# First loads, step orders, the clearing at the seam and the gather of further rows rearranged in a fused mixer and mixture-of-experts layer

### What is the reference?

```python
h = rms_norm(x, mix_norm_g)
a_h, a_b, a_c, q, k, v, z, beta, alpha = split(h @ w_in)         # 1024 -> 3592
y_a = group_rms_norm(a_b * causal_dwconv(a_c * a_h, conv_a_w))   # 8 groups of 64
y_b = gated_deltanet(q, k, v, z, beta, alpha)                    # 4 heads of 128, chunks of 64
x = x + concat(y_a, y_b) @ w_out
h = rms_norm(x, ffn_norm_g)
x = x + hier_moe(h)      # best of 4 groups, best 2 of its 8 experts, SwiGLU 1024-512-1024
return rms_norm(x, final_norm_g)
```

### What does the change do?

The first loads are the gain of the first norm and the first block of x; the three loads of the router go behind the input weights. The wait for ten small loads ahead of all is replaced by waits for six, one or three loads where they are used, and the constants of VectorE are made after the first norm. Steps of TURN with several waits are split in two or three, which stand apart in the orders; the second half of a step keeps its work. At the seam xb, xo and half of `stage` are cleared by ScalarE instead of VectorE and POOL. The indices of the further rows are worked out with expert 0 instead of expert 1, and the first two gathers of further rows stand behind the loads of expert 3's weights.

```diff
-A_ORDER = ["X", "G1", "H0", "C0", "G2", "B0", "H1", "S0", "C1", "Q0", "B1", "Q1", "S1", "Q2", "Q3", "Q4", "Q5", "Z0", "Z1", "KN0", "KN1"]
+A_ORDER = ["X", "Xn", "G1", "G1b", "H0", "H0g", "C0", "G2", "M0", "B0", "G3", "H1", "H1s", "S0", "C1", "Q0", "h0", "M1", "B1", "Q1", "h1", "Q1s", "c0", "S1", "c1", "Q2", "h2", "c2", "Q3", "h3", "c3", "Q4", "h4", "c4", "Q5", "h5", "Z0", "c5", "Z1", "Zk", "Zq", "Zv", "Ks", "KN0", "KN1"]
...
     "DVE": """
-        A1.H0 A1.C0 A1.G2 A1.B0 B0.r1 A1.S0 A1.C1 D-1.N0 B0.kt1 B0.r2 D-1.N1 A1.Q0 A1.B1 B0.vt0 B0.r3 D-1.T00 A1.Q1 B0.vt1 A1.S1 B0.r4 D-1.T01 A1.Q2 B0.r5
-        A1.Q3 A1.Q4 D-1.L0 D-1.T10 C0.K0 A1.Q5 C0.K1 D-1.T11 A1.Z0 C0.K2 D-1.L1 C0.K3 D-1.R B1.bg C0.E0 C0.E1 D-1.RK D0.W00 B1.kk D0.W01 B1.qk A2.X D0.W10
-        D0.W11 A2.G1 B1.kt0""",
+        D-1.L0 A1.c1 B0.r5 A1.c2 A1.c3 A1.c4 C0.K0 A1.c5 C0.K1 D-1.T10 D-1.T11 C0.K2 C0.K3 D-1.L1 D-1.R C0.E0 C0.E1 B1.bg D-1.Rg D-1.RK D0.W00 B1.kk D0.W01
+        B1.qk A2.Xn D0.W10 D0.W11 B1.kt0 A2.G1 A2.G1b A2.H0g A2.C0 B1.r1 A2.M0 A2.B0 A2.G3 B1.kt1 B1.r2 D0.N0 A2.S0 A2.C1 A2.M1 B1.vt0 B1.r3 D0.N1 D0.T00
+        A2.B1 D0.T01 B1.vt1 B1.r4 A2.c0 A2.S1""",
...
     "PE": """
-        D-1.W11 B0.n1 B0.b1 B0.kt0 B0.r1 B0.n2 A1.G1 A1.H0 A1.C0 A1.G2 A1.B0 A1.H1 B0.b2 B0.kt1 B0.r2 A1.S0 A1.C1 A1.Q0 B0.n3 A1.B1 B0.b3 A1.Q1 D-1.T00 B0.vt0
-        B0.r3 D-1.T01 B0.n4 B0.b4 B0.vt1 A1.S1 A1.Q2 B0.r4 B0.n5 A1.Q3 B0.r5 D-1.L0 A1.Q4 B0.w0 B0.w1 A1.Q5 D-1.T10 C0.V0 D-1.T11 C0.K0 C0.V1 A1.Z0 C0.K1
-        C0.V2 A1.Z1 C0.K2 A1.KN0 A1.KN1 C0.V3 D-1.L1 C0.K3 C0.E0 B1.bg C0.E1 D-1.RK B1.e0 B1.e1 B1.kk B1.qk D0.W00 D0.W01 A2.X B1.nt D0.W10""",
+        A1.S1 A1.Q2 A1.Q3 B0.r5 A1.Q4 B0.w0 B0.w1 A1.Q5 C0.V0 D-1.T10 A1.Z0 A1.Z1 C0.K0 C0.V1 D-1.T11 C0.K1 C0.V2 C0.K2 C0.V3 A1.KN0 A1.KN1 C0.K3 D-1.L1 C0.E0
+        B1.bg C0.E1 D-1.RK B1.e0 B1.e1 B1.kk D0.W00 D0.W01 D0.W10 B1.qk B1.nt A2.X D0.W11 B1.n1 B1.b1 B1.kt0 B1.r1 B1.n2 B1.b2 A2.G1 A2.H0 A2.C0 A2.G2 A2.B0
+        B1.kt1 A2.H1 B1.r2 B1.n3 B1.b3 A2.S0 A2.C1 B1.vt0 B1.r3 A2.Q0 B1.n4 B1.b4 D0.T00 D0.T01 A2.B1 A2.Q1 B1.vt1 B1.r4 B1.n5 D0.L0""",
...
     def sp_program(e):
+        e.dma_start(out=g1_s[:], in_=g1).then_inc(d_g, 16)
         e.dma_start(out=xs, in_=x_blk[0]).then_inc(d_x, 16)
-        e.dma_start(out=g1_s[:], in_=g1).then_inc(d_small, 16)
...
-        e.dma_start(out=g2c_s[:], in_=g2c).then_inc(d_small, 16)
-        e.dma_start(out=wr_s[:], in_=wr_r).then_inc(d_small, 16)
-        e.dma_start(out=g2bc[:], in_=bass.AP(g2_h, 0, [[0, 128], [1, D]])).then_inc(d_small, 16)
         e.dma_start(out=ab_s[:, 0, :], in_=bass.AP(alog_h, 0, [[0, 128], [1, 4]])).then_inc(d_small, 16)
         e.dma_start(out=ab_s[:, 1, :], in_=bass.AP(dtb_h, 0, [[0, 128], [1, 4]])).then_inc(d_small, 16)
+
+        e.wait_ge(d_w[11], 16)
+        e.dma_start(out=g2c_s[:], in_=g2c).then_inc(d_late, 16)
+        e.dma_start(out=wr_s[:], in_=wr_r).then_inc(d_late, 16)
+        e.dma_start(out=g2bc[:], in_=bass.AP(g2_h, 0, [[0, 128], [1, D]])).then_inc(d_late, 16)
...
     def pool_program(e):
...
-        e.memset(stage, 0.0).then_inc(s_fz, 1)
+        e.memset(xw[:, 0:6144], 0.0).then_inc(s_fz, 1)
...
-        e.wait_ge(s_Td, Td.at(0, "OZ"))
+        e.wait_ge(s_az, 2)
         rows_in(0)
         rows_in(1)
...
         e.wait_ge(s_fz, 1)
+        e.wait_ge(s_az, 3)
         more_weights_in(0)
         rows_in(3)
-        more_rows_in(0)
-        more_rows_in(1)
         for i in range(NE):
...
+            if i == 0:
+                more_rows_in(0)
+                more_rows_in(1)
             results_out(i)
...
     def pe_program(e):
-        e.wait_ge(s_kp, 34)
-        e.wait_ge(s_kd, 11)
-        e.wait_ge(d_wba, 16)
+        e.wait_ge(s_kp, 1)
...
                 elif n == "G1":
+                    if b == 0:
+                        e.wait_ge(s_kp, 34)
+                        e.wait_ge(s_kd, 7)
+                        e.wait_ge(d_wba, 16)
...
     def act_program(e):
-        e.wait_ge(d_small, 16 * 10)
-        e.activation(out=ab_s[:, 0, :], in_=ab_s[:, 0, :], func=AF.Exp).then_inc(s_kd, 1)
-        e.wait_ge(s_kp, 34)
...
                 elif n == "G1":
+                    if b == 0:
+                        e.wait_ge(s_kp, 34)
+                        e.wait_ge(d_small, 16 * 6)
+                        e.activation(out=ab_s[:, 0, :], in_=ab_s[:, 0, :], func=AF.Exp).then_inc(s_ab, 1)
...
+        e.activation(out=f2(xb[:].rearrange("p a b c -> p (a b) c")), in_=ident_f[0:RP, 0:1].to_broadcast([RP, NXB * 2 * D]), func=AF.Copy, scale=0.0).then_inc(s_az, 1)
+        e.activation(out=f2(xo[:]), in_=ident_f[:, 0:1].to_broadcast([128, 2 * D]), func=AF.Copy, scale=0.0).then_inc(s_az, 1)
+        e.activation(out=xw[:, 6144:12288], in_=ident_f[:, 0:1].to_broadcast([128, 6144]), func=AF.Copy, scale=0.0).then_inc(s_az, 1)
         rows_turned(0)
...
     def dve_program(e):
...
-        e.memset(xb[:], 0.0).then_inc(s_Td, 1)
-        e.memset(xo[:], 0.0).then_inc(s_Td, 1)
         e.wait_ge(d_ts, 16)
         e.tensor_copy(out=ts_f[:], in_=ts_i[:]).then_inc(s_Td, 1)
```

More of the change, by code:

```diff
@@ L107 @@
+        D0.W01 A2.Xn B1.n1 B1.b1 A2.G1 B1.n2 A2.H0 A2.H0g A2.C0 A2.G2 B1.b2 D0.W11 A2.G3 A2.H1 A2.H1s D0.N0 A2.S0 B1.n3 A2.C1 D0.N1 B1.b3 A2.Q0 D0.T00 B1.n4
+        D0.T01 B1.b4 A2.Q1 A2.Q1s B1.n5 A2.S1 A2.Q2 A2.Q3 B1.w0 B1.w1 B1.bq A2.Q4 C1.V0 A2.Q5 A2.Z0 A2.Z1 A2.Zk C1.K0""",
     "DVE": """
-        A1.H0 A1.C0 A1.G2 A1.B0 B0.r1 A1.S0 A1.C1 D-1.N0 B0.kt1 B0.r2 D-1.N1 A1.Q0 A1.B1 B0.vt0 B0.r3 D-1.T00 A1.Q1 B0.vt1 A1.S1 B0.r4 D-1.T01 A1.Q2 B0.r5
-        A1.Q3 A1.Q4 D-1.L0 D-1.T10 C0.K0 A1.Q5 C0.K1 D-1.T11 A1.Z0 C0.K2 D-1.L1 C0.K3 D-1.R B1.bg C0.E0 C0.E1 D-1.RK D0.W00 B1.kk D0.W01 B1.qk A2.X D0.W10
@@ L122, in in_order @@
     steps = []
-    for i in range(-2, NB + 3):
+    for i in range(-4, NB + 4):
         for word in TURN[engine].split():
@@ L206, in build @@
     s_kp, s_kd, d_small, d_wba, d_z = sem("s_kp"), sem("s_kd"), sem("d_small"), sem("d_wba"), sem("d_z")
-    d_x = sem("d_x")
+    d_x, d_g, d_late, s_ab = sem("d_x"), sem("d_g"), sem("d_late"), sem("s_ab")
     d_w = [sem("d_w%d" % i) for i in range(14)]
@@ L250, in emptied, with b_bank @@
         return s, c.at(tok[1], name)
+    def b_bank(n):
+        return 3 + (Bp.pos.get(n, 1) - 1) % 4
     def sb(st, name, shape, dt):
@@ L557, in pool_program @@
     def pool_program(e):
+        e.memset(ones_b[:], 1.0).then_inc(s_kp, 1)
         e.memset(zt[:], EMPTY).then_inc(s_kp, 1)
@@ L617, in pool_program @@
                     e.tensor_copy(out=prod[:, 2 * u:2 * u + 2, 0:2], in_=prod[:, 2 * u:2 * u + 2, TB:TB + 2]).then_inc(s_Ag, 1)
-                elif n[0] == "Q":
+                elif n[0] == "Q" and n != "Q1s":
                     i = int(n[1])
@@ L627, in pool_program @@
                     e.tensor_copy(out=raw[:, sl, :, 0:3], in_=halo[:, 2 * i:2 * i + 2, :]).then_inc(s_Ag, 1)
+                elif n[0] == "h":
+                    i = int(n[1])
+                    sl = i % 2
                     e.wait_ge(s_Aa, Aa.at(b, "QE%d" % i))
@@ L644, in pool_program @@
                     e.tensor_tensor(out=GU[:], in0=u64[:, None, :].to_broadcast([128, 8, 64]), in1=t_g[:, par, :, None].to_broadcast([128, 8, 64]), op=ALU.mult).then_inc(s_Bg, 1)
+                elif n == "mb":
+                    e.wait_ge(s_Ad, Ad.at(b, "G"))
                     if b:
@@ L669, in pool_program @@
                     e.tensor_tensor(out=cumm[:], in0=cumm[:], in1=m_kk[:, t, :], op=ALU.add).then_inc(s_Dg, 1)
-                for t in range(2):
-                    for w in range(2):
+            elif st == "D" and n == "SC":
+                for w in range(2):
+                    for t in range(2):
                         e.wait_ge(s_Dd, Dd.at(b, "I%d" % (w + 1)))
@@ L825, in pe_program @@
             elif st == "B":
-                bk = b_bank(b, n)
+                bk = b_bank(n)
                 quads = [(p * 4 + h, p, h, hf) for p in range(2) for h in range(4) for hf in range(2)]
@@ L962, in pe_program @@
                 bk = shared_bank((st, b, n))
+                e.wait_ge(s_Ba, Ba.at(b, "Q21"))
                 e.matmul(ps(bk), lhsT=ones_b[:], rhs=q2[:, j, :], start=True, stop=False)
@@ L984, in pe_program @@
                     t = int(n[1])
+                    if b == 0:
+                        e.wait_ge(s_kd, 10)
                     e.wait_ge(s_Dd, Dd.at(b, "LO%d1" % t))
@@ L1041, in gate_up @@
             e.wait_ge((h_wu if n in PRE_EXPERTS else d_wu)[s], 16 * LOADS[n])
+            if n == 1:
+                e.wait_ge(s_Td, Td.at(0, "IO"))
             if n:
@@ L1108, in pe_program @@
                 turn(i + 1)
+            if i == 0:
+                e.wait_ge(s_Td, Td.at(0, "TOF"))
+                e.wait_ge(s_hm, 1)
+                e.transpose(ps(3, 32, 480), to_f[:], ident_f[0:32, 0:32]).then_inc(s_Tp, 1)
             down(i)
@@ L1159, in act_program @@
             if st == "A":
-                k = USE[(st, b, n)]
```

(130 more changed lines are left out.)

32 lines of the change are left out of this document (12 added, 20 removed), and 2 rows, old and new, of the table Aa.

### What does the profiler show before the change?

One profiled execution on the slowest core, in us unless ns is written; L12 is line 12 of the kernel. 1 busy time (PEld: TensorE's weight loads), 2 busy tenths in 40 slices (PEclk: granted clock), 3 DMA queues, 4 the chain that ended last, 5 costly groups with the idle time before them and its releaser, 6 DMA issues.

```text
span 1515.7 us, 30656 instructions; the slowest of 8 cores (1472.6 to 1515.7 us)
## 1 busy us (share of the span) xinstructions
PE 1131.1 (75%) x10383; PEld 757.8 (50%) x10383; DVE 761.2 (50%) x1518; ACT 767.3 (51%) x1256; POOL 464.3 (31%) x599
## 2 busy tenths in 40 slices
PE   0569898889798878877618358879878879879845
PEld 0447474646556454644316235546645556556511
DVE  0457485757667665764462033434434434434328
ACT  0366666565656546563303044645545545546727
POOL 5032121212213231213154324435434435534100
PEclk9979697969888887977659769989999999999979
DMA  9902344362637384459961979889889889888199
GB/s 156 189 30 43 99 88 108 75 122 62 96 92 120 85 94 102 75 95 166 117 163 34 213 151 227 140 191 231 157 193 202 181 197 183 193 207 155 33 323 330
DMA packets 58615, 216.51 MB, mean 143 GB/s; under 512 B 19862, under 2 KB 20310, under 8 KB 41312
## 3 DMA queue, kind: packets, MB, share of 16 engines
q0 software_dynamic: 34960, 127.01, 50.2%
q1 hardware_dynamic: 23504, 87.53, 17.2%
HBM read 495.72 MB, written 73.16 MB: 375 GB/s over the span
## 4 chain that ended last, share of the span: by engine, by line
PE 42%; DMA 17%; issue 15%; ACT 12%; DVE 11%; POOL 1%; another core or an unknown queue 1%; DVEq 1%; SPq 1%; ACTq 0%; POOLq 0%
DMA xw<-w_exp,widx 11%; PE psum L823 8%; PE psum L1075 6%; PE psum L1057 6%; PE psum L976 4%; PE psum L1039 4%; PE psum L1046 3%; PE psum L1093 2%; DMA ab_s<-dtb 2%; ACT xw L1391 2%; DVE St L1600 2%; DMA w<-Ys_scr 1%; DVE acc L1483 1%; DMA H_scr<-h2b 1%; ACT w L1397 1%
## 5 line engine op out<-in xcount | busy, mean ns | idle before, releaser
L823 PE MATMUL psum<-hT,win 128*128 128x256 bf16 x1792 | 234.3, 292 | 0.0
L1391 ACT CAST xw<-xw 128x2048 bf16<-128x2048 f32 x90 | 167.8, 1897 | 108.2 <-DMA xw<-w_exp,widx 107.8
L823 PEld LDWEIGHTS psum<-hT,win 128*128 128x128 bf16 x1792 | 182.5, 105 | 34.9 <-issue 1.5
L1075 PE MATMUL psum<-xw,xoT 128*128 128x512 bf16 x480 | 122.7, 414 | 72.3 <-ACT xw L1391 72.3
L1764 DVE CAST xw<-xw 128x2048 bf16<-128x2048 f32 x90 | 107.6, 1223 | 89.6 <-DMA xw<-w_exp,widx 89.5
L1057 PE MATMUL psum<-w,hmid 128*96 128x512 bf16 x512 | 118.6, 386 | 7.7 <-DVE hmid L1771 6.3
L1483 DVE SCALAR_TENSOR_TENSOR acc<-raw,dcw_s,acc 128x256 f32<-128x256 f32 x288 | 118.4, 480 | 0.9 <-issue 0.4
L1075 PEld LDWEIGHTS psum<-xw,xoT 128*128 128x128 bf16 x480 | 49.2, 105 | 135.3 <-issue 94.0
L722 POOL DMA_INDIRECT xw<-w_exp,widx x30 | 30.9, 1031 | 221.1 <-ACT osil L1420 126.7
L1039 PE MATMUL psum<-xbT,w 128*128 128x192 bf16 x1024 | 93.6, 252 | 4.8 <-issue 4.8
L1046 PE MATMUL psum<-xbT,w 128*128 128x192 bf16 x1024 | 92.1, 249 | 6.2 <-DMA w<-w_exp 5.7
(11 more groups left out here) (323 smaller groups left out, 2227.8 us busy)
## 6 DMA issues: line engine op xcount, KB each, us to landing
w<-w_exp POOLq DMA_DIRECT2D x66, 1024.0 KB, 15.0
Wb_scr<-w_exp POOLq DMA_DIRECT2D x30, 1024.0 KB, 10.9
w<-Wb_scr SPq DMA_DIRECT2D x30, 1024.0 KB
acc<-x_blk SPq DMA_DIRECT2D x8, 1024.0 KB, 9.0
xt<-x_tok SPq DMA_DIRECT2D x16, 512.0 KB
x_scr<-xt SPq DMA_DIRECT2D x16, 512.0 KB, 2.6
xw<-x_scr SPq DMA_DIRECT2D x16, 512.0 KB
w<-Ys_scr SPq DMA_DIRECT2D x32, 256.0 KB, 7.4
```

The source lines that it names most:

```text
L823: mm = e.matmul(ps(bk, TB, TB * j), lhsT=win[:, i0 + j, kc, :], rhs=hT[:, kc, :], start=(kc == 0), stop=(kc == 7))
L1075: mm = e.matmul(ps(bk), lhsT=xoT[:, kc, :], rhs=w[:, kc, :], start=(kc == 0), stop=(kc == 7))
L1391: e.copy(out=wov[:, 4096 * c + lo:4096 * c + hi], in_=stage[:, 4096 * c + lo:4096 * c + hi]).then_inc(s_cA, 1)
```

### What were the times without the change?

| what | before |
|---|---|
| median of 3 runs | 1515.47 us (1509.33 to 1519.0) |
| time of the profiled execution | 1517.23 us |
| its span, slowest core (core 1) | 1515.7 us |
| spans of the eight cores | 1472.6 to 1515.7 us |
| PE busy | 1131.1 us, 75% |
| DVE / ACT / POOL busy | 761.2 / 767.3 / 464.3 us |
| chain that ended last | PE 42%, DMA 17%, issue 15%, ACT 12%, DVE 11% |
| largest item of the chain | DMA xw<-w_exp,widx, 11% |

### Faster or slower?

New time over old: 0.9858, so faster.

The changed kernel takes 1493.87 us (median of 21 runs) against 1514.94 us before, a ratio of 0.9858 with a 95% interval from 0.9839 to 0.9876: 21 us faster, about half of the 41 us forecast, inside the range. Up to expert 3 the eight cores of that execution agree within 11 us, and core 1 is shown, as before.

A forecast was written before the change was run, and what follows sets the result against it. The prediction took the expert stage as bound by weight transfers and TensorE together, after a dense stage and a seam. It summed 15 + 6 + 16 + 4 = 41 us, so 1474 us, range 1448 to 1500 us.

The forecast's parts named there:

- the expert stage's 16 us: Expert stage: with the gather of further rows behind the weights, transfers start some 20 us sooner, of which 16 us stays.
- Start, 15 us: Kernel start: first norm and constants run earlier, only six small loads awaited; 15 us of 21 us comes back.
- Seam, 6 us: Seam: two clearings ahead of VectorE's index chain go to idle ScalarE, and POOL's halved clearing ends earlier; 6 us.
- Dense stage, 4 us: Dense stage: the new orders meet a TensorE already busy 137.8 of 160 us; 4 us in all.
- The way to the other side: Eight dense blocks: split steps add engine waits, 7 us each, 56 us against 37 us, so 1534 us; slower by over 1%: 0.04.

### Why was the prediction right in direction and half in size?

The main cause of the measured 21 us is the gather of the further rows. Before, POOL stood 20 us at it and the weight loads of expert 3 came after it; now they come first. With that part alone put back in the changed kernel, the kernel took 1512.84 us, a ratio to before of 1.0001 (0.9974 to 1.0028): the whole gain was gone. With that part alone on the kernel before, the one run that counts took 1488.16 us against 1508.81 us for the fastest run of the kernel before. The forecast gave this part 16 us; it brought 19 us by the first comparison and 21 us by the second. Its argument, that the transfers idle while POOL waits and TensorE then starves, is what the profiles show: the time from expert 2's SiLU to expert 3's fell from 58 to 31 us. Expert 2 itself came 11 us later, so that expert 3 starts 16 us sooner.

The step that failed is the adding up. The forecast summed 15 us at the start, 6 us at the seam and 4 us in the dense stage with the expert stage's 16 us, as if each reached the end. As the change stands the first three bring nothing measurable together: that is the ratio of 1.0001 above. Each is there: the second block begins 21 us sooner, the routing ends 44 us sooner. But the gap from there to the first gather of rows grew from 18 to 68 us, and the first gather is issued at 777 us, where it was 775 us. Three things fall together in POOL's order, which the change also rearranged, in lines that the diff doesn't print. The weight casts (30 transfers of 1 MB that convert expert weights during the dense stage) begin at 198 us instead of 138 us, so that 12 of 30 come after 570 us. The six weight loads of experts 0 and 1 come among them, 48 us sooner on core 1. And the token scatters, which write the table that the seam reads back, are issued behind both. POOL waited 32.8 us for the scatters of one block, and the last one took 21.3 us to land. The forecast read the new orders as a matter of the engines and not of the order in which POOL feeds transfers.

That this backlog, and not the pace of the expert stage, ate the gain is shown by moving the casts. Each turn of the orders works on one new block and holds four casts. With the casts begun two turns earlier, and nothing else of the changed kernel altered, it took 1458.26 us, a ratio to before of 0.9619 (0.9555 to 0.9682): the gap at the seam is 12.5 us, and the last scatters land in 2 to 3 us, although the second block begins only 3 us sooner than before there, at 97.9 us. With six casts in a turn the gap was 12.3 us too, but the kernel took 1488.87 us, because the casts then delayed each next block of x and the later blocks took 89 us each instead of 79 us. The rest of the expert stage, from expert 3 on, takes 622 to 627 us before and in the four kernels with the casts moved or the gather put back, so what they gain or lose, they gain or lose ahead of it.

Point by point:

- Start, 15 us: with six casts in a turn, where the seam is free, putting the old start back cost 12.4 us (1501.31 against 1488.87 us) by the medians and 9 us by the ratios. That is near the forecast, but four measurements of the one kernel leave the size loose.
- Seam, 6 us, for moving two clearings off VectorE: with the casts moved (six in a turn, with the new start or the old, and two turns earlier) the gap from the routing to the first gather is 12.3 to 12.5 us, against 18.0 us in the kernel before and 18.5 us in it with the gather alone, both with the old clearing. No run changed the clearing alone, so the 6 us fit but aren't isolated. As the change stands it is hidden behind the scatters.
- Dense stage, 4 us: mis-sized. The later blocks take 79 us instead of 83 us, and apart from the start the routing ends 23 us sooner. Which of the orders does it, or the later casts, was not tried.
- The way to the other side, 7 us lost in each block to the split steps, did not come; the blocks became shorter.
- The sum: of the 41 us forecast 25 us did not reach the end, and the gather brought 19 to 21 us instead of 16 us; so the direction held and half the size was missing. That the time still fell inside the range is owed to its width: it reached down to a gain of 15 us, and one of four terms filled it alone.

The Trainium skill (DMA: Bandwidth & Descriptors, section "Two DMAs through the same engine are not ordered") says that within one queue of one DMA engine descriptors start in order. The trace agrees: scatters issued by 692 us behind loads of 635 to 639 us and later casts landed at about 743 us, and those with little ahead of them, in the kernel with the casts two turns earlier, took 2 to 3 us. They stood in line in POOL's own queue and did not merely share the engines: SyncE's stores of 512 KB, issued within the same microseconds, landed in 12 to 19 us on the eight cores, the scatters in 55 to 71 us.

### What carries over to other kernels?

When an engine's order of work is rearranged, list what it issues to its DMA queue and when: here small scatters that the next stage waits for landed 55 to 71 us after their issue, behind transfers of 1 MB that the same engine had issued ahead of them. A gain ahead of the seam counted only once the transfers at its entry moved ahead with it, so look at the DMA share in front of such a place before adding up. And spread background transfers over stretches that are empty, rather than thickening them where a block's own loads come in.

### What did the runs show of the hardware that was not expected?

A token scatter (`Tv_scr<-tokid,dv`) landed in 2 to 3 us where the DMA share was 0.10, and in 55 to 71 us behind POOL's own casts and loads at a share of 1.02. In those same microseconds stores of 512 KB on SyncE's queue landed in 12 to 19 us. A block of x, on SyncE's queue too, landed in 19.7 us instead of 9.0 us when POOL issued six casts in a turn instead of four. While it loaded, the engines were full in both kernels (shares of 1.00 and 0.96 on core 1), although the shares from 320 to 560 us are 0.78 and 0.65. In the packets of core 0, POOL's queue took 0.74 to 0.76 of the engines while one of the last four blocks loaded with six casts, and 0.33 to 0.49 with four. So another queue kept these transfers from standing behind the casts, but not from sharing the engines with them.
